# The second block's eight input units for k, v, pin, cc, cx and cb in the seven-product form

## The diff under test

The eight units k (two), v (two), pin, cc, cx and cb run through `fast_products` in place of `p_unit`. GpSimd prepares their weights, the first one ahead of the load of the memory input, the others behind it, in two tiles by turns, so that a unit's preparation waits until the unit two before it has been multiplied. VectorE makes the combined inputs of `c.h` and puts each unit's result together. ScalarE's eight copies of results become eight copies of the first product, and two copies that turn v into its layout.

```diff
-              ("b2_q", 2, 0), ("b2_k", 2, 0), ("b2_v", 2, 0), ("b2_pin", 1, 0), ("b2_cc", 1, 0),
-              ("b2_cx", 1, 0), ("b2_cb", 1, 0), ("b2_out", 0, 4), ("mem_k", 0, 4),
+              ("b2_q", 2, 0), ("b2_k", 0, 2), ("b2_v", 0, 2), ("b2_pin", 0, 1), ("b2_cc", 0, 1),
+              ("b2_cx", 0, 1), ("b2_cb", 0, 1), ("b2_out", 0, 4), ("mem_k", 0, 4),
...
 def prep_tile(c, z):
 
+    if z < FAST_Z["b2_in"]:
+        tile = early_tile(c, z)
+        return [tile[:, i] for i in range(3)]
     if z < FAST_Z["mem_k"]:
-        return early_tile(c, z)
+        pair = (c.hid, c.t1)[z % 2]
+        return [x.rearrange("p (k n) -> p k n", k=4) for x in (pair[:, 0, :], pair[:, 1, :], c.th[:, z % 2, :])]
...
 def b2_tensor(c, pe):
-    for name in ("b2_k", "b2_v"):
-        n0, q0 = PLAN[name]
-        for u in range(2):
-            p_unit(c, pe, n0 + u, q0 + u, c.h, token_major=name == "b2_v")
-        if name == "b2_k":
-            rms_tensor(c, pe, NK["mem"])
+    n0, z0, g0 = PLAN["b2_k"][0], FAST_Z["b2_in"], FAST_G["b2_in"]
+    ht = c.work[4][:, :, :].rearrange("p a b -> p (a b)").rearrange("p (s k t) -> p s k t", s=4, k=4)
+
+    def fast_unit(u, token_major=False, between=None):
+        n, g = n0 + u, g0 + u
+        pe.wait_ge(S["fw_ready"], 4 * (z0 + u) + 4)
+        if u < 2:
+            for q in range(PLAN["b2_k"][1] - 4 + 2 * u, PLAN["b2_k"][1] - 2 + 2 * u):
+                c.wait_read(pe, q)
+        else:
+            pe.wait_ge(S["fast_read"], g - 1)
+        fast_products(c, pe, n, z0 + u, range(4), lambda k, j, t: c.h[:, 2 * k + j, t * P:t * P + P],
+                      lambda k, m: ht[:, m, k, :], g, True, True,
+                      (lambda: pe.wait_ge(S["in_spread"], 8)) if u == 0 else None, token_major, between=between)\
+            .then_inc(S[f"unit_done{n % UNITS}"], 1)
+
+    fast_unit(0)
+    fast_unit(1)
+    rms_tensor(c, pe, NK["mem"])
+    fast_unit(2, True)
+    fast_unit(3, True)
...
     def unit(name, between=None):
-        n0, q0 = PLAN[name]
-        p_unit(c, pe, n0, q0, c.h, between=between)
+        fast_unit(PLAN[name][0] - n0, between=between)
...
 def b2_scalar(c, act):
-    for u in range(2, 6):
...
+    g0 = FAST_G["b2_in"]
+    for u in range(4):
+        copy_first(c, act, g0 + u)
+        if u == 1:
             rms_root(c, act, NK["mem"])
...
+        if u > 1:
+            act.wait_ge(S["fast_read"], g0 + u + 1)
+            nc.scalar.activation(V.v[:, :, (u - 2) * 256:(u - 2) * 256 + 256].rearrange("p t (i n) -> p i t n", i=2),
+                                 V.turned[u - 2].rearrange("p (i t n) -> p i t n", i=2, t=2), ACT.Copy)\
+                .then_inc(S["b2_v_kept"], 1)
...
         if s in B2_UNITS:
...
+            copy_first(c, act, g0 + PLAN[B2_UNITS[s]][0] - PLAN["b2_k"][0])
...
 def b2_vector(c, dve, ch):
+    def summed(name, u, out):
+        u += PLAN[name][0] - n0
+        fast_sum(c, dve, g0 + u, out, lambda: c.wait_done(dve, n0 + u), ch)
+
+    dve.wait_ge(S["xn_ready"], 8 * NK["b1_out"] + 8)
+    spread_input(c, dve, c.h, W[4], S["in_spread"], 4)
     for u in range(2):
         rescaled(c, dve, "b2_q", u, V.q[:, 2 * u:2 * u + 2, :])
 
     for b in range(4):
         add_squares(c, dve, NK["mem"], b)
+    for u in range(2):
+        summed("b2_k", u, V.k[:, 2 * u:2 * u + 2, :].rearrange("p a b -> p (a b)"))
     c.wait_read(dve, PLAN["b2_q"][1] + 1)
     rms_vector_gain(c, dve, NK["mem"], lambda b: ("mem_norm_3", b), c.work[7], c.work[7])
+    summed("b2_v", 0, V.turned[0])
     dve.wait_ge(S["xn_ready"], 8 * NK["mem"] + 8)
-    spread_input(c, dve, c.work[7], c.xn, S["in_spread"], 4)
+    spread_input(c, dve, c.work[7], c.xn, S["in_spread"], 8)
+    summed("b2_v", 1, V.turned[1])
...
+    def mixer(name):
+        dst = {"b2_pin": V.pin, "b2_cc": V.cc, "b2_cx": V.cx, "b2_cb": V.cb}[name]
+        summed(name, 0, dst.rearrange("p a b -> p (a b)"))
+
     for s in range(9):
 
+        if s in (2, 4, 6):
+            mixer({2: "b2_pin", 4: "b2_cc", 6: "b2_cx"}[s])
         if s == 3:
             moving_sum(0)
             moving_sum(1)
...
             dve.wait_ge(S["b2_prob"], hd + 1)
+    mixer("b2_cb")
     dve.wait_ge(S["b2_side_mm"], 2)
...
+            pool.wait_ge(S["h_ready"], 1)
+            prepare_weights(c, pool, "b2_in", slice(0, 1))
             pool.wait_ge(S["h_ready"], HR["b1_out"])
             pool.dma_start(c.work[7][:, :, :], mem).then_inc(S["late_loaded"], 16)
 
+            prepare_weights(c, pool, "b2_in", slice(1, None))
             pool.wait_ge(S["b2_mixed"], 1)
```

More of the change, by code:

```diff
@@ L502 @@
 FAST = ["b2_ffn", "l0_ffn1", "l0_ffn2", "l1_ffn1", "l1_ffn2"]
-FAST_ORDER = ["b1_fast", "mem_k", "b2_ffn", "mem_v", "l0_ffn1", "l0_x", "l0_ffn2", "l1_ffn1", "gm", "l1_x", "l1_ffn2"]
+FAST_ORDER = ["b1_fast", "b2_in", "mem_k", "b2_ffn", "mem_v", "l0_ffn1", "l0_x", "l0_ffn2", "l1_ffn1", "gm", "l1_x", "l1_ffn2"]
 PREPS = 3
@@ L513, in fast_counts @@
             start, units, outs = PLAN["b1_q"][0] + 2, 10, 10
+        elif name == "b2_in":
+            start, units, outs = PLAN["b2_k"][0], 8, 8
         elif name in ("mem_k", "mem_v"):
@@ L565, in prep_tile @@
         flat = c.pad[:, :, :].rearrange("p a b -> p (a b)")[:, 0:1536]
-    return flat.rearrange("p (s k n) -> p s k n", s=3, k=4)
+    tile = flat.rearrange("p (s k n) -> p s k n", s=3, k=4)
+    return [tile[:, i] for i in range(3)]
 def quarters(c, n):
@@ L585, in prepare_weights @@
             c.wait_done(pool, FAST_UNIT[z - tiles(z)])
-        v.tensor_tensor(s[:, 0], a[1][0], a[1][1], ALU.add).then_inc(S["fw_ready"], 1)
+        v.tensor_tensor(s[0], a[1][0], a[1][1], ALU.add).then_inc(S["fw_ready"], 1)
         pool.wait_ge(S["fw_ready"], 4 * z + 1)
-        v.tensor_tensor(s[:, 1], s[:, 0], a[0][0], ALU.subtract).then_inc(S["fw_ready"], 1)
+        v.tensor_tensor(s[1], s[0], a[0][0], ALU.subtract).then_inc(S["fw_ready"], 1)
         v.tensor_tensor(a[1][0], a[0][0], a[1][0], ALU.subtract).then_inc(S["fw_ready"], 1)
         pool.wait_ge(S["fw_ready"], 4 * z + 2)
-        v.tensor_tensor(s[:, 2], a[0][1], s[:, 1], ALU.subtract).then_inc(S["fw_ready"], 1)
+        v.tensor_tensor(s[2], a[0][1], s[1], ALU.subtract).then_inc(S["fw_ready"], 1)
 def fast_base(g):
-    if g < FAST_G["mem_k"]:
+    if g < FAST_G["b2_in"]:
         return 2 * (g % 2)
-    if any(0 <= g - FAST_G[name] < 4 for name in ("mem_k", "mem_v")):
+    if g < FAST_G["b2_ffn"] or 0 <= g - FAST_G["mem_v"] < 4:
         return 2 - 2 * (g % 2)
@@ L614, in fast_products @@
     left = {"p1": lambda k: w[:, k, 0, 0, :], "p2": lambda k: w[:, k, 1, 0, :], "p4": lambda k: w[:, k, 1, 1, :],
-            "p7": lambda k: w[:, k, 0, 1, :], "p5": lambda k: s[:, 0, k, :], "p6": lambda k: s[:, 1, k, :],
-            "p3": lambda k: s[:, 2, k, :]}
+            "p7": lambda k: w[:, k, 0, 1, :], "p5": lambda k: s[0][:, k, :], "p6": lambda k: s[1][:, k, :],
+            "p3": lambda k: s[2][:, k, :]}
     right = {"p1": lambda k: xs(k, 0, 0), "p2": lambda k: xs(k, 1, 0), "p3": lambda k: xs(k, 1, 1),
@@ L1425, in b2_views @@
         cv = [W[9][:, 2 * i:2 * i + 2, :] for i in range(4)]
+        turned = [W[9][:, 2 * i:2 * i + 2, :].rearrange("p a b -> p (a b)") for i in range(2)]
     return V
@@ L1449, in scores @@
         if p == 0:
-            for u in range(4):
+            for u in range(2):
                 c.wait_read(pe, qq + u)
+            pe.wait_ge(S["fast_read"], g0 + 2)
         else:
@@ L1475, in outputs @@
         if p == 0:
-            for u in range(4, 6):
-                c.wait_read(pe, qq + u)
+            pe.wait_ge(S["b2_v_kept"], 2)
         else:
@@ L1513, in b2_tensor @@
     turn(7)
-    n0, _ = PLAN["b2_out"]
+    nd, _ = PLAN["b2_out"]
     pe.wait_ge(S["b2_o_read"], 2)
@@ L1518, in b2_tensor @@
             pe.wait_ge(S["b2_mixed"], 3)
-        d_unit(c, pe, n0 + u, lambda k: V.mix[:, 2 * u + k, :], u == 0, u == 3,
+        d_unit(c, pe, nd + u, lambda k: V.mix[:, 2 * u + k, :], u == 0, u == 3,
                before={2: lambda: pe.wait_ge(S["b2_mixed"], 2), 4: lambda: outputs(3),
@@ L1535, in mem_unit @@
     if u == 0:
[L1536 to L1540, removed]
+        pe.wait_ge(S["in_spread"], 12)
+    if u < 4 or u % 4 > 1:
         pe.wait_ge(S["fast_read"], g - 1)
@@ L1552, in b2_scalar @@
         squares(c, NK["mem"], b, c.work[7])
-    n0, q0 = PLAN["b2_q"]
-    for u in range(2, 6):
-        if u == 4:
+    g0 = FAST_G["b2_in"]
+    for u in range(4):
+        copy_first(c, act, g0 + u)
+        if u == 1:
             rms_root(c, act, NK["mem"])
[L1557 to L1564, removed]
+        if u > 1:
[3 more added lines that the diff above has]
+                .then_inc(S["b2_v_kept"], 1)
     for s in range(11):
@@ L1595, in b2_vector @@
 def b2_vector(c, dve, ch):
-    S, nc, V = c.S, c.nc, b2_views(c)
+    S, nc, V, W = c.S, c.nc, b2_views(c), c.work
     v = nc.vector
+    n0, g0 = PLAN["b2_k"][0], FAST_G["b2_in"]
+    def summed(name, u, out):
[3 more added lines that the diff above has]
```

(13 more changed lines are left out.)

## The program it belongs to

```python
def hybrid_layer(x, w_in, conv_w, w_pool, pool_scale, w_out, ...):
    h = x @ w_in                                   # 1024 -> 3*512 + 4*256
    sizes = [ATTN_WIDTH, ATTN_WIDTH, ATTN_WIDTH, CONV_WIDTH_2, CONV_WIDTH_2, CONV_WIDTH_2]
    q, k, v, cb, cc, cx, pin = jnp.split(h, list(np.cumsum(sizes)), axis=-1)
    attn = moba_attention(to_heads(q), to_heads(k), to_heads(v), rel_bias)
    attn = attn.transpose(0, 2, 1, 3).reshape(B, S, ATTN_WIDTH)
    conv = cb * causal_dwconv(cc * cx, conv_w)
    pool = pool_mixer(pin, w_pool, pool_scale)
    mix = jnp.concatenate([attn, conv, pool], axis=-1) @ w_out
    x = layer_norm(DEEPNORM_ALPHA * x + mix, ln1_g, ln1_b)
    up = causal_dwconv(x @ w_up, ffn_conv_w) + ffn_conv_b
    u, g = jnp.split(up, 2, axis=-1)
    ff = (u * jax.nn.silu(g)) @ w_down
    return layer_norm(DEEPNORM_ALPHA * x + ff, ln2_g, ln2_b)
```

## Baseline

| what | value |
|---|---|
| median of three runs | 2012.01 us (2011.0 to 2012.75) |
| span of the profiled execution | 2007.1 us |
| TensorE matmul busy | 1980.4 us, 99% of the span |
| VectorE busy | 1118.8 us, 56% |
| ScalarE busy | 417.8 us, 21% |
| GpSimd busy | 1125.5 us, 56% |
| the chain that ended last | TensorE 97%, VectorE 2%, issue 1% |
| granted TensorE clock, in tenths, 40 slices | 9 in each |

### Profiler output for the unedited kernel

How to read it: one execution, slowest core, us unless ns; L and a number is a source line. 1 busy time by engine, 2 the same in 40 slices (tenths; PEclk the granted TensorE clock), 3 DMA queues, 4 the chain that set the end, 5 groups by cost and what they waited for, 6 DMA issues and landing times.

```text
span 2007.1 us, 40483 instructions
## 1 busy us (share of the span) xinstructions
PE 1980.4 (99%) x17368; PEld 1887.8 (94%) x17368; DVE 1118.8 (56%) x1957; ACT 417.8 (21%) x895; POOL 1125.5 (56%) x856
## 2 busy tenths in 40 slices
PE   8999999999999999999989999999999999999998
PEld 7998888999999999878889999999999999999998
DVE  6865145566426773437765577526761453556742
ACT  1353022233203001033322310011001231220011
POOL 0820003588885888300103578886888677548884
PEclk9999999999999999999999999999999999999999
DMA  8464443444444444433004344444444544434441
GB/s 309 162 167 164 147 168 132 157 169 168 169 168 158 170 169 170 163 126 126 4 3 147 127 166 169 170 169 153 169 170 170 201 164 152 147 126 168 169 168 64
DMA packets 44077, 307.98 MB, mean 153 GB/s; under 512 B 5321, under 2 KB 5577, under 8 KB 8065
## 3 DMA queue, kind: packets, MB, share of 16 engines
q1 hardware_dynamic: 40752, 291.78, 40.2%
q0 software_dynamic: 2144, 7.58, 1.4%
q10 hardware_dynamic: 1008, 6.10, 0.7%
HBM read 302.80 MB, written 2.62 MB: 152 GB/s over the span
## 4 chain that ended last, share of the span: by engine, by line
PE 97%; DVE 2%; issue 1%; DMA 0%; ACT 0%; SPq 0%; DVEq 0%
PE ps L629 65%; PE ps L254 12%; PE ps L315 5%; PE ps L273 3%; PE ps L288 1%; PE ps L1881 1%; PE ps L333 1%; PE ps L251 1%; PE ps L2530 1%; PE ps L2538 1%; PE ps L2524 1%; PE ps L1856 1%; PE ps L405 0%; PE ps L2546 0%; DMA sb_ring<-stream 0%
## 5 line engine op out<-in xcount | busy, mean ns | idle before, releaser
L629 PE MATMUL ps<-sb_work,sb_ring 128*128 128x128 f32 x4160 | 499.6, 275 | 0.3 <-DVE sb_work L2181 0.3
L629 PEld LDWEIGHTS ps<-sb_work,sb_ring 128*128 128x128 f32 x4160 | 481.9, 192 | 1.0 <-issue 0.5
L586 POOL TENSOR_TENSOR sb_table<-sb_ring 128x512 f32<-128x512 f32 x138 | 177.3, 1285 | 356.3 <-PE ps L629 202.7
L629 PE MATMUL ps<-sb_work,sb_table 128*128 128x128 f32 x2336 | 296.8, 275 | 0.0
L589 POOL TENSOR_TENSOR sb_ring<-sb_ring 128x512 f32<-128x512 f32 x209 | 288.6, 1381 | 0.0
L629 PEld LDWEIGHTS ps<-sb_work,sb_table 128*128 128x128 f32 x2336 | 278.5, 192 | 0.0
L588 POOL TENSOR_TENSOR sb_table<-sb_table,sb_ring 128x512 f32<-128x512 f32 x138 | 192.8, 1397 | 10.8
L629 PE MATMUL ps<-sb_xn,sb_ring 128*128 128x128 f32 x1600 | 195.1, 275 | 0.0
L629 PEld LDWEIGHTS ps<-sb_xn,sb_ring 128*128 128x128 f32 x1600 | 187.5, 192 | 0.6
L591 POOL TENSOR_TENSOR sb_table<-sb_ring,sb_table 128x512 f32<-128x512 f32 x138 | 184.5, 1337 | 0.0
L586 POOL TENSOR_TENSOR sb_pad<-sb_ring 128x512 f32<-128x512 f32 x66 | 84.5, 1280 | 134.4 <-PE ps L629 110.6
(11 more groups left out here) (462 smaller groups left out, 3082.5 us busy)
## 6 DMA issues: line engine op xcount, KB each, us to landing
sb_ring<-stream SPq DMA_DIRECT2D x275, 1024.0 KB, 4.8
sb_table<-decay ACTq DMA_DIRECT2D x2, 768.0 KB, 20.0
bias_rows<-sb_relg POOLq DMA_DIRECT2D x1, 1536.0 KB, 35.5
sb_con<-consts ACTq DMA_DIRECT2D x1, 1216.0 KB, 10.0
sb_table<-lora POOLq DMA_DIRECT2D x1, 1152.0 KB, 6.1
sb_h<-x SPq DMA_DIRECT2D x2, 512.0 KB, 6.2
sb_ring<-stream SPq DMA_DIRECT2D x2, 512.0 KB, 8.0
sb_work<-gates ACTq DMA_DIRECT2D x1, 1024.0 KB, 14.6
```

Of the source, the lines that this page charges most:

```text
L586: v.tensor_tensor(s[:, 0], a[1][0], a[1][1], ALU.add).then_inc(S["fw_ready"], 1)
L629: ins = mm(fast_bank(c, g, b)[:, i * P:i * P + P], *(sides[::-1] if token_major else sides), start=first and i == 0 and j == 0, stop=last ...
```

## Forecast, written ahead of the run

TensorE was taken to bound the kernel; VectorE's chain, 13 us longer, less some 6 us idle time and 2.6 us earlier start, delays the last transposes about 4 us; cb adds 0.5: +4.5 us, 2016.5 us, range 2010.5 to 2021.

## Timing with the edit

About level: a run takes 0.24% more time than it did.

The changed kernel is slower by 0.24%: the ratio is 1.0024 with a 95% interval of 1.0016 to 1.0033, medians 2014.37 us against 2010.62 us in eight runs each. By the ratio that is 4.8 us, between 3.2 and 6.6; the plain difference of the medians is 3.75. It is clear of the noise, but small. The profiled execution spans 2012.8 us against 2007.1.

A forecast was written before the change was run, and what follows sets the result against it.

The forecast's parts named there:

- VectorE chain: Softmax chain in the attention stretch: grows about 13 us, mostly absorbed by idle time and earlier start; last transposes 4 us later.
- TensorE's gain: Eight units on TensorE: 6.25 us each in place of 6.9, giving back 5.3 us, 2.6 before the first scores.
- A sum's price: Putting one unit's products together on VectorE: four operations, three of 0.42 us and a shorter one, about 1.7 us.
- The late sum of cb: VectorE's sum of cb ahead of the pooling result: adds some 0.5 us to the output projection's wait.
- the sums for k and v fit into idle time: VectorE's sums for k and v, ahead of the attention steps: absorbed by its idle time, so no cost.
- the four others stand in the chain: VectorE's sums of pin, cc, cx and cb: put about 7 us into the softmax chain, whose waits are small.
- VectorE's operations beside GpSimd: Head scalings in the softmax chain: 1.17 us in place of 0.29 beside GpSimd's preparation, 5 to 6 us more in all.

## Afterwards

### Why the prediction was right, and where its steps were off

**The main cause.** The kernel became slower because VectorE's queue around the attention stretch ran full, and TensorE, which had waited 0.19 us there, then waited 6.8 us, for VectorE and for ScalarE behind it. The larger part is GpSimd's preparation of the weights, which ran beside VectorE and stretched its operations: with that preparation cut to 4 elements per partition, and all else as changed, the last transposes came 7.4 us earlier and the kernel was level with before (0.9997). The smaller part is the sums, the operations by which VectorE puts a unit's products together: with the sums of pin, cc, cx and cb cut as well the transposes came another 2.2 us earlier and the kernel was 0.13% faster than before.

**The direction was right; the size was right in part by luck.** The prediction said +4.5 us, from a VectorE chain that grows beyond its idle time; measured were 4.8 us (3.2 to 6.6). The 2016.5 us named lie 2.1 above the measured median, 1.4 of it because the kernel before came out at 2010.62 us over eight runs and not 2012.01. The mechanism is the forecast one, but the terms of the sum were not: the chain was to grow by 13 us, with 6 us of idle time and an earlier start of 2.6 to absorb it, so that the last transposes come about 4 us later. In the profiles it grew by 19.6, 12.4 us of idle time and 1.3 of earlier start absorbed it, and the last transposes came 5.8 us later. The growth and the idle time were both too small by more than 6 us, and these errors nearly cancelled. As for the chances, 0.55 was on slower without a limit being named: 0.24% is clear of the noise, but by a limit of 2% it would count as the same, which had 0.37.

**TensorE's gain was right.** The prediction gave each unit 6.25 us in place of 6.9 and 2.6 us back before the first scores. Measured were 6.25 us, and 25.96 us from k to the first scores in place of 28.58.

**A sum's price was right.** The prediction said about 1.7 us; they took 1.58. The late sum of cb cost 0.34 us in the output projection, where 0.5 was forecast.

**Wrong step: that the sums for k and v fit into idle time, and the four others stand in the chain.** k's did fit. v's two, 3.2 us, did not: its second sum stood behind the memory's spread (four operations that make the combined inputs of the memory), and that behind the memory's gains (eight that scale the memory input), both of which GpSimd had stretched, by 6.4 us together. So the first head's logits were made 4.3 us after its scores, and TensorE's longest wait, 3.33 us, came before the first transposes, where none was forecast. With the memory's spread put behind the convolution this wait was gone and the last transposes came 3.8 us earlier. Of the four other sums, counted at 7 us, only those of pin, cc and cx, 4.7 us, stand ahead of the last transposes; cb's begins behind the last scaling.

**Mis-sized term: VectorE's operations beside GpSimd.** The prediction took 5 to 6 us, in the scaling of three heads, which its own rows do not give: three delays of 0.88 us (0.29 to 1.17) in each of three heads are 7.9. It was 11.7: 2.5 in the scaling of one head, 2.9 in the moving sums of pin, and 6.4 in the gains and the spread, which were not looked at because they lie ahead of the attention steps. The idle time there was left out as well: 6.47 us stood just ahead of the first logits, besides the 6.7 between the heads that the prediction put at 6.

**Not foreseen: the clock.** Behind the waits TensorE's granted clock fell to 0.56 and 0.54 of full for some microseconds, and its records there took 4.4 us more. Taken away by itself it gave almost nothing: with extra matmuls in the waits the clock stayed at full and the last transposes moved by 0.2 us, because VectorE set their start. But TensorE was just as late in the changed kernel, where the last transposes began without a wait, 0.07 us behind the end of VectorE's last scaling. So the lower clock counts as soon as VectorE is relieved: with the four sums cut alone the gain was 0.6 us, with the clock held up too 2.6 us in all.

### What to carry to other kernels

A form that saves TensorE work by making other engines prepare and put together is paid on those engines' queues: add up the idle time of the busiest of them over the whole stretch up to the point that TensorE waits for, ahead of the visible waits too, and set the new work against it. Price work on GpSimd also by what it does to VectorE's operations that run at the same time; in this kernel that was 11.7 us of VectorE's time against 7.9 for the added sums. Before a lowered clock is called the cause, hold it up and see whether the end moves.

### What the runs showed of the hardware

Which of VectorE's operations GpSimd stretched was clear-cut in these traces. Operations with both inputs in SBUF (a spread operation 0.69 to 1.75 us, eight gains 3.25 to 5.81), scalings within SBUF (0.29 to 1.17, 0.35 to 1.25) and copies within SBUF (0.17 to 1.08 for 8 elements per partition) grew; the sums, which read PSUM and SBUF, took 0.42 us in the middle of GpSimd's operations (at 288.35 in the changed kernel), as without them. Reductions were not stretched either (0.41 us at 299.65 beside GpSimd, as without it). The trace shows this as longer operations and not as idle time, so the waits do not name it.

The Trainium skill says, on the page "SBUF — State Buffer", section "Who interferes with whom", that VectorE and GpSimd share one pair of SBUF ports, that a VectorE operation with two SBUF inputs contends with a GpSimd one that reads SBUF, that scalings within SBUF can, and that one with at most one SBUF input outside the two-port modes does not. The traces agree with the last three by the rows just named; the ports themselves no trace shows.

More TensorE work made a stretch shorter: with the four sums cut, 13 useless matmuls in two waits brought the last transposes from 71.5 to 69.6 us behind k's first matmul. The granted clock in that stretch was 1.00 with them, and without them 0.55 and 0.57 behind the waits. In the changed kernel TensorE had fallen to the lower level behind a wait of 3.33 us, and behind three of 0.67, 1.92 and 0.85 us in quick order.
